# Gate and up weights of a mixture of experts in SBUF, eight neighbouring rows to a partition

### What does this kernel compute?

```python
def reference(x, ...):
    # hn = rms_norm(x); projection; dilated attention and a recurrent branch; x = x + mix @ w_out
    x = x + hier_moe(rms_norm(x, norm_ffn), router_group_w, ..., expert_w_gate, expert_w_up, expert_w_down)

def expert_mlp(xb, wg, wu, wd):
    return (jax.nn.silu(xb @ wg) * (xb @ wu)) @ wd
# SEQ 2048, D_MODEL 1024, 32 experts of width 512, the best 2 experts of one of 4 groups for each token,
# float32. Rows are sorted by expert and cut into blocks of 128; each block takes one expert's weights.
```

### Which lines change?

Row r of a gate or up matrix lay in partition r mod 128, place r // 128. It now lies in partition r // 8, place r mod 8. Each partition thus reads four neighbouring rows of 2 KB per piece, 8 KB in one run, and 16 KB for both pieces. The down weights stay as they were. So that the transposes of xr and of h_t bring the matching rows together, VectorE now writes column 8q + k of a normalised row to place 128k + q of h_t, that is, with 512 bytes between values that it writes one after the other. The router weights are laid out in the same way.

```diff
@@ mix, sync @@
-            sync.dma_start(wr[:, :, 0:GROUPS], wr_g[0].rearrange("(k p) n -> p k n", p=P)).then_inc(router_in, 16)
-            sync.dma_start(wr[:, :, GROUPS:], wr_e[0].rearrange("(k p) n -> p k n", p=P)).then_inc(router_in, 16)
+            sync.dma_start(wr[:, :, 0:GROUPS], wr_g[0].rearrange("(p k) n -> p k n", p=P)).then_inc(router_in, 16)
+            sync.dma_start(wr[:, :, GROUPS:], wr_e[0].rearrange("(p k) n -> p k n", p=P)).then_inc(router_in, 16)
@@ mix, vector @@
-                    dve.scalar_tensor_tensor(out=h_t[:, jb, :], in0=x_t[:, jb, :], scalar=st[:, 5:6],
-                                             in1=gf[:, :], op0=ALU.mult, op1=ALU.mult).then_inc(hn_done, 1)
+                    dve.scalar_tensor_tensor(out=h_t[:, jb, :].rearrange("p (k q) -> p q k", q=P),
+                                             in0=x_t[:, jb, :].rearrange("p (q k) -> p q k", q=P),
+                                             scalar=st[:, 5:6], in1=gf[:, :].rearrange("p (q k) -> p q k", q=P),
+                                             op0=ALU.mult, op1=ALU.mult).then_inc(hn_done, 1)
@@ of_expert @@
-    return ap[0][bass.ds(e, 1), :, :].rearrange("a (k p) n -> (a p) k n", p=P)
+    v = ap[0][bass.ds(e, 1), :, :]
+    if ap.shape[-2] == DM:
+        return v.rearrange("a (p k) n -> (a p) k n", p=P)
+    return v.rearrange("a (k p) n -> (a p) k n", p=P)
```

### What did one profiled run look like?

One profiled execution on the slowest core, in us unless ns is written; L12 is line 12 of the kernel. 1 busy time (PEld: TensorE's weight loads), 2 busy tenths in 40 slices (PEclk: granted clock), 3 DMA queues, 4 the chain that ended last, 5 costly groups with the idle time before them and its releaser, 6 DMA issues. The chain is left out here.

```text
span 2208.1 us, 37215 instructions
## 1 busy us (share of the span) xinstructions
PE 1980.5 (90%) x10882; PEld 1655.6 (75%) x10883; DVE 1310.4 (59%) x2307; ACT 1081.8 (49%) x1842; POOL 602.3 (27%) x668
## 2 busy tenths in 40 slices
PE   6989999998599998847998938999999999999995
PEld 4778677777499888746887727777888887788884
DVE  4464553635355555457787666886646677764662
ACT  3453545334466777652222226774535566554551
POOL 2150522504100000014333332343222332332221
PEclk9999999999799999878999959999999999999998
DMA  5235243332434444444566328999777799897782
GB/s 168 79 128 177 95 163 104 110 100 86 167 127 141 137 153 144 154 143 163 199 204 171 108 83 283 371 371 315 240 246 240 246 326 343 310 321 218 228 266 48
DMA packets 202434, 423.70 MB, mean 192 GB/s; under 512 B 16147, under 2 KB 68371, under 8 KB 202364
## 3 DMA queue, kind: packets, MB, share of 16 engines
q1 hardware_dynamic: 181292, 357.56, 46.7%
q0 software_dynamic: 21072, 65.26, 11.2%
HBM read 349.96 MB, written 72.81 MB: 191 GB/s over the span
## 5 line engine op out<-in xcount | busy, mean ns | idle before, releaser
L938 ACT ACTIVATE b_p<-b_sc,b_ow 128x256 f32<-128x256 f32 (+1 forms) x384 | 172.4, 450 | 103.4 <-DVE b_ow L990 97.8
L535 DVE TENSOR_TENSOR a_w_lo<-a_w_raw,a_w_hi 128x512 fp32r<-128x512 f32 x160 | 129.8, 860 | 145.1 <-ACT a_w_hi L423 144.1
L2082 DVE TENSOR_TENSOR e_d_lo<-routing_raw,e_d_hi 128x2048 fp32r<-128x2048 f32 x64 | 145.0, 2293 | 54.0 <-ACT e_d_hi L2012 53.5
L2156 PE MATMUL e_g_ps<-e_g_hi,e_x_lo 128*128 128x512 f32 x376 | 150.3, 400 | 25.1 <-DVE e_x_lo L2087 18.7
L2082 DVE TENSOR_TENSOR e_g_lo<-routing_raw,e_g_hi 128x2048 fp32r<-128x2048 f32 x64 | 144.6, 2287 | 40.8 <-ACT e_g_hi L2012 39.9
L678 PE MATMUL a_mm_ps<-a_w_hi,a_hn_lo 128*128 128x512 f32 x384 | 155.6, 405 | 12.5 <-DVE a_w_lo L535 12.5
L2082 DVE TENSOR_TENSOR e_u_lo<-routing_raw,e_u_hi 128x2048 fp32r<-128x2048 f32 x64 | 144.8, 2287 | 17.6 <-ACT e_u_hi L2012 17.2
L2156 PE MATMUL e_y_ps<-e_d_hi,e_m_lo 128*128 128x512 f32 x376 | 151.2, 402 | 3.8 <-issue 2.3
L2156 PE MATMUL e_u_ps<-e_u_hi,e_x_lo 128*128 128x512 f32 x376 | 151.3, 402 | 1.2 <-DVE e_u_lo L2082 1.1
L679 PE MATMUL a_mm_ps<-a_w_lo,a_hn_hi 128*128 128x512 f32 x384 | 150.7, 392 | 0.0
L680 PE MATMUL a_mm_ps<-a_w_hi,a_hn_hi 128*128 128x512 f32 x384 | 150.7, 392 | 0.0
(11 more groups left out here) (282 smaller groups left out, 4716.5 us busy)
## 6 DMA issues: line engine op xcount, KB each, us to landing
routing_raw<-expert_w_gate SPq DMA_DIRECT2D x64, 1024.0 KB, 10.6
routing_raw<-expert_w_up SPq DMA_DIRECT2D x64, 1024.0 KB, 9.0
routing_raw<-expert_w_down SPq DMA_DIRECT2D x64, 1024.0 KB, 9.5
a_w_raw<-w_in SPq DMA_DIRECT2D x40, 1024.0 KB, 5.6
b_qk_in<-qkv SPq DMA_DIRECT2D x48, 512.0 KB, 4.5
attn_o<-b_ow POOLq DMA_DIRECT2D x48, 264.0 KB, 4.6
c_ob<-attn_o SPq DMA_DIRECT2D x16, 792.0 KB, 7.4
qkv<-a_z SPq DMA_DIRECT2D x24, 512.0 KB, 4.9
```

The costliest lines, as they stand in the source:

```text
L535: dve.tensor_tensor(w_lo[:, j, piece(q), :], w_raw[:, j, piece(q), :], w_hi[:, j, piece(q), :].bitcast(F32), ALU.subtract).then_inc(wlo_do ...
L938: act.activation(p[:, k % 4, x, w:], sc[:, k % 2, x, w:], ACT.Exp, scale=-1.0, bias=ow[:, j, D_ATTN + h:D_ATTN + h + 1], accum_out=ow[:, j ...
L2082: dve.tensor_tensor(lo[:, c, :], raw[:, c, :], hi[:, c, :].bitcast(F32), ALU.subtract).then_inc(done, 1)
L2156: pe.matmul(out, s_lo[:, k, :], w_hi(k), start=(k == 0), stop=False)
```

### How fast was the old version?

| what | value |
|---|---|
| time, median of 3 runs (lowest to highest) | 2212.04 us (2204.37 to 2214.82) |
| profiled execution: its time, its span | 2209.53 us, 2208.1 us |
| TensorE matmul busy | 1980.5 us (90%) |
| VectorE busy | 1310.4 us (59%) |
| ScalarE busy | 1081.8 us (49%) |
| stage c, 1100 to 1260 us: TensorE, VectorE busy of 160 us | 152.32, 124.51 us |
| stage e, 1340 to 1450 us: TensorE, VectorE busy of 110 us; DMA share, rate | 107.30, 91.78 us; 1.03, 367 GB/s |
| stage e, 1650 to 1850 us: TensorE busy of 200 us; DMA share, rate | 198.21 us; 0.83, 270 GB/s |
| loads of gate, up, down pieces | 64 each, 1024 KB, median landing 10.6, 9.0, 9.5 us |
| share of the whole chain that ended last: DMA of expert_w_up, of expert_w_down | 8%, 1% |

### What was predicted before the run?

TensorE's 17.72 us per block was taken to bound nearly all of the expert stage, saturated DMA only two stretches; 2212 - 12 (loads) + 2 (strided write) = 2202 us, range 2190 to 2218.

### Did it help?

The edit hardly moved the run time (-0.35%).

| kernel | median of its runs | ratio to before, 95% interval |
|---|---|---|
| before | 2210.61 us (20 runs) | |
| after | 2202.9 us (2196.96 to 2213.08, 20 runs) | 0.9965 (0.9953 to 0.9977) |

The change makes the kernel 0.35% faster, 7.7 us by the medians. The profiled execution has a span of 2202.3 us, against 2208.1 us.

The account below looks back on a forecast made before the run.

Parts of the forecast that it names:

- Only two stretches can gain, 19 us in all: Expert stage: only stretches of 9 and 11 blocks lag TensorE's 17.72 us per block, so faster loads can give 19.0 us.
- The DMA engines are saturated there, and a longer run gains what a run costs beside its bytes: Both lagging expert-stage stretches: DMA shares 1.00 and 0.96; longer runs with the same bytes save only per-run cost.
- 12 of the 19 us come back: Expert stage: faster gate and up loads recover 12 us of the 19 as likeliest; no row showed the 8 KB rate.
- The strided write costs 2 us since most of it hides behind TensorE: Mix stage: writing h_t takes 0.64 us more per tile, 10 us of VectorE work, mostly hidden; 2 us added.
- The sum of -10 us: Whole kernel: 12 us gained by the loads less 2 us for the strided write, 2212 to 2202 us.
- The strongest way to the slower side: Whole kernel: loads gain nothing and the strided write adds 10 us, 2222 us; slower by over 0.5% had chance 0.11.
- Its queue bound by bytes alone: Expert-stage loads, first condition of the slower case: bytes and not runs bind the queue, so the loads gain nothing.
- Its write at twice its time, half of it showing: Mix stage, second condition of the slower case: 1.28 us more per tile, half showing in 16 steps, 10 us.

### Why was the prediction right, and which terms were off?

The cause of the measured time: gate and up weights in 8 KB runs instead of 2 KB let the busy DMA engines move more bytes a second, and the expert stage got 14.9 us shorter (863.9 to 849.0 us between its first and last transposes of gathered rows); the strided write of the normalised rows gave 5 us of it back in the mix stage (c). The kernel went from 2210.61 to 2202.9 us. Beside other runs of the kernel before, with a median of 2208.45 us, three variants were measured. With the new loads and a plain write it took 2197.28 us; with the strided write and the old loads, 2216.9 us; with everything in its new place but read in runs of 2 KB, 2217.74 us.

**Only two stretches can gain, 19 us in all: right.** The prediction took TensorE's 17.72 us to a block as the floor, and counted two stretches, of 9 and of 11 blocks, that took 19.0 us more than that. After the change they take 5.1 us more: the first stretch lags by 5.1 instead of 10.0 us, the second by nothing instead of 9.1. From the end of the first stretch on every block takes exactly 17.72 us, never less. Another 1.1 us of the 14.9 came from the first blocks of the stage, outside both stretches (64.6 to 63.5 us).

**The DMA engines are saturated there, and a longer run gains what a run costs beside its bytes: right, and shown.** Their busy share in the two stretches stayed (1.00 and 0.96, then 0.98 and 0.97) while the rate rose from 354 to 367 and from 336 to 355 GB/s. With the run length put back and the rows left in their new places the rate in the first stretch was 353 GB/s at a share of 1.00, and the gain in the kernel's time was gone. From the busy time of the hardware queue, a run costs some 7 to 11 ns beside its bytes: that time is 998 us with the change, 1031 us before and 0.460 x 2215.4 = 1019 us with the runs put back, and (1019 - 998) x 16 engines / 49,152 runs is 7 ns, (1031 - 998) x 16 / 49,152 is 11. These are estimates from shares given to a tenth of a per cent, from one execution each. The two kernels that changed the loads or the write alone fit them, with 0.452 x 2194.9 = 992 us and 0.460 x 2219.5 = 1021 us, and widen the range to 7 to 13 ns.

The Trainium skill bears on this in "DMA: Bandwidth & Descriptors", section "Why small descriptors are slow (HBM only)": each packet has a fixed cost of about 3 bus cycles, and 32 bytes of descriptor travel with each operation. By its formula 2048/32 + 3 = 67 cycles for 2 KB, and 8192/32 + 3 = 259 for 8 KB, an estimate of 3.4% less time for the bytes of gate and up. These are 134 of the queue's 358 MB, so of its 1031 us the estimate would save about 13 us. This case agrees in direction and shows more, 21 to 34 us less queue time.

**12 of the 19 us come back: the size was a little low.** Measured are 14 of the 19 (19.0 to 5.1 us of lag), and 14.9 with the first blocks of the stage. The second stretch, which was only 4.7% slower than TensorE's pace, ended. The first, at 6%, kept half its lag, and there the chain of waits now goes round another loop, with the DMA engines still at a share of 0.98: a down piece lands in 13.8 us, ScalarE copies it in 1.93, VectorE makes the low part in 2.30, and only then does SyncE load the next into the same buffer, 18.8 us around. With longer runs for the down weights too, those 13.8 us stayed as they were, and the stretch was 1.1 us shorter.

**The strided write costs 2 us since most of it hides behind TensorE: this step failed.** The write was forecast to take 0.64 us more per tile, and took 0.78 us more. Of the 12.5 us over 16 tiles about 5 (4.3 to 5.9) showed: the mix stage (from its first transposes to those of the expert stage) took 308.5 and 309.0 us with the plain write and 313.8, 314.1, 313.3 and 314.4 us with the strided one. The forecast read TensorE's 152 busy of 160 us as a cover for VectorE. They are no cover: TensorE also waits for VectorE's results, among them the strided rows themselves, and these waits grew. Groups of TensorE in the mix stage (count, busy us, mean ns, idle before and releaser), first of before, then of after:

```profile
L1757 PE MATMUL c_y_ps<-c_w_hi,c_r_lo 128*128 128x512 f32 x128 | 55.3, 432 | 2.8 <-DVE c_r_lo L1718 1.9 <-DVE c_x_t L1502 1.0
...
L1797 PE MATMUL c_h_ps<-routing_ident,c_h_t 128*128 128x128 f32 x128 | 20.6, 314 | 7.9 <-DVE c_h_t L1726 7.9
L1791 PE MATMUL c_l_ps<-c_ones,c_rsq 128*128 128x1 f32 x128 | 17.2, 255 | 7.8 <-DVE c_lg L1682 7.7
```

```profile
L1759 PE MATMUL c_y_ps<-c_w_hi,c_r_lo 128*128 128x512 f32 x128 | 55.8, 436 | 2.9 <-DVE c_r_lo L1718 1.9 <-DVE c_x_t L1502 1.0
L1760 PE MATMUL c_y_ps<-c_w_lo,c_r_hi 128*128 128x512 f32 x128 | 52.8, 412 | 0.0
...
L1799 PE MATMUL c_h_ps<-routing_ident,c_h_t 128*128 128x128 f32 x128 | 20.6, 314 | 9.3 <-DVE c_h_t L1726 9.3
L1793 PE MATMUL c_l_ps<-c_ones,c_rsq 128*128 128x1 f32 x128 | 18.1, 263 | 9.5 <-DVE c_lg L1682 9.0 <-DVE c_place L1586 0.4
```

The idle time before these groups grew by 3.2 us, nearly all of it ended by VectorE. The wait for the strided rows (c_h_t) is 7.9 us in both kernels with the plain write and 9.3 us in all four with the strided one. The rest of the delay is not settled. From the first to the last transposes of attention outputs TensorE was idle 14.6 and 16.3 us with the plain write, and 17.0 to 19.1 us with the strided one. Its busy time there was 227.7 and 227.1 us with the plain write, and between 227.7 and 230.3 us with the strided one, the shortest at a granted clock of 0.96 and the longest at 0.94. By which waits the delay builds up from tile to tile was only read from these rows and not tested.

**The sum of -10 us came out near the measured -7.7 us with both terms too small.** Gain and cost were each about 3 us larger than forecast, and cancelled; that part of the hit is luck. The strongest way to the slower side that the forecast named had two conditions. Its queue bound by bytes alone is refuted by the runs put back to 2 KB. Its write at twice its time, half of it showing, was too dear at 10 us, but 5 of the 12.5 us added do show: with the strided write and the old loads the kernel gets slower, 2216.9 us, ratio 1.0035 (1.0010 to 1.0060).

### What carries over to other kernels?

- Find the ceiling of faster loads block by block: count blocks between two marks of TensorE in the chain of waits, and subtract its pace. Here 201 MB of weight loads could give 19 us and no more.
- Where the DMA engines' share is at 1, runs of 2 KB still leave some per cent against 8 KB. They count where the loads miss the pace by no more than that.
- A layout is paid for somewhere. Price the strided write by its own duration, and don't take the busy share of the busiest engine as a cover for an engine that feeds it: here 5 of 12.5 us got through.

### What did the runs show of the hardware?

- VectorE's scalar_tensor_tensor of 128 x 1024 float32 took 1.28 us with a contiguous output and 2.06 us with 512 bytes from one value written to the next, reads contiguous in both. With the strided output the reads too are described in groups of eight values, and no run separates the two. The Trainium skill, in "SBUF — State Buffer", section "Door 1: The DMA port swizzle", says that SBUF works in lines of 16 bytes and that each access to a new line pays a penalty; this trace agrees, with a factor of 1.6 in duration where one operand of three is strided.
- At a DMA share of about 1, the rate of all transfers together rose by 4 to 6% when the runs of 56% of the bytes went from 2 to 8 KB (in the first stretch of before, 32 gate and up pieces of 1.05 MB out of 59.9 MB).
